# A new order of items in both attentions of a one-core, three-block model kernel, and finer waits for the row maxima

### Which function is being tuned?

```python
def differential_attention(q, k, v, lam):        # block 1, 4 heads with 2 maps each
    s = einsum(q, k) - slopes * dist ; s = where(causal, s, -inf)
    pr = softmax(s)
    w = pr[:, :, 0] - lam * pr[:, :, 1]
    return einsum(w, v)
def forgetting_attention(q, k, v, cum_log_f):    # block 1, 8 heads of 64
    s = einsum(q, k) + (cq - c_t) ; s = where(causal, s, -inf)
    return einsum(softmax(s), v)
```

### Which lines change?

The items are the same, with the same operands. Their order in each engine's queue is new, and is written out as a list of "if this iteration has it, item(step)". With `it` as the iteration, in parentheses the step:

- TensorE: turn 4 (it-2), scores 0 (it), turn 2 (it-2), turn 3 (it-2), scores 1 (it), values (it-3), turn 0 (it-1), turn 1 (it-1), scores 2 (it).
- ScalarE: exponential 6 (it-2), 0 (it-1), copy 2 (it-3), exponential 1 (it-1), copy 3 (it-3), exponentials 3, 5 (it-1), copies 0, 1 (it-2), exponentials 2, 7, 4 (it-1).
- VectorE: maxima 4, 7, 6 (it-1), copy (it-2), output (it-4), maxima 0, 1 (it), sums (it-1), maximum 3 (it), scaling of h=0 (it-1), maximum 5 (it), scaling of h=1 (it-1), maximum 2 (it).

So the turned tiles of a step now come in the order 0, 1, 4, 2, 3, and the maxima in the order 0, 1, 3, 5, 2, 4, 7, 6. The function `normalise` is split into `sums` and `scale`, and the helpers that count semaphores follow the new order. Every maximum, not only the first, now waits for turned tiles of step s-2, and only for those that read its own row block.

```diff
+        TURN_ORDER, COPY_ORDER, MAX_ORDER = (0, 1, 4, 2, 3), (0, 1, 2, 3), (0, 1, 3, 5, 2, 4, 7, 6)
+        def max_of_tile(n):
+            s, tile, h = n // 6, n % 6 // 2, n % 2
+            return max(max_of(s, j) for j in range(8) if SCORE_OF[j] == (tile, h))
...
                 def turn(s, i):
-                    n = turns_before(s) + i
-                    if i >= 2:
-                        copied(s, i - 2)
-                    elif s > first:
-                        copied(s - 1, turns(s - 1) - 2 + i)
-                    if i == 0:
-                        pe.wait_ge(sem("att_ready"), ready_before(s) + 1)
-                    elif i == 2 and turns(s) == 5:
-                        pe.wait_ge(sem("att_ready"), ready_before(s) + 2)
-                    last_tile = i == turns(s) - 1
+                    if i not in turn_order(s):
+                        return
+                    n = turn_number(s, i)
+                    if n >= turns_before(first) + 2:
+                        copied(n - 2)
+                    pe.wait_ge(sem("att_ready"), ready_before(s) + (2 if s >= N_DIFF and i >= 2 else 1))
+                    last_tile = i == 4
...
-                for s in range(first, last + 2):
-                    half = (turns(s - 1) - 1) // 2
-                    if s < last:
-                        scores(s, 0)
-                        scores(s, 1)
...
-                    if s >= first + 2:
-                        values(s - 2)
+                for it in range(first, last + 3):
+                    if first <= it - 2 < last:
+                        turn(it - 2, 4)
+                    if first <= it < last:
+                        scores(it, 0)
+                    if first <= it - 2 < last:
+                        turn(it - 2, 2)
+                    if first <= it - 2 < last:
+                        turn(it - 2, 3)
+                    if first <= it < last:
+                        scores(it, 1)
+                    if first <= it - 3 < last:
+                        values(it - 3)
+                    if first <= it - 1 < last:
+                        turn(it - 1, 0)
+                    if first <= it - 1 < last:
+                        turn(it - 1, 1)
+                    if first <= it < last:
+                        scores(it, 2)
...
-                    if j == 0 and s >= first + 2:
-                        dve.wait_ge(sem("att_turned"), turns_before(s - 1))
+                    if s >= first + 2:
+                        reads = [i for i in turn_order(s - 2) if i in ((0, 1) if h == 0 or s - 2 < N_DIFF else (2, 3))[0:qi + 1] or i == 4 and qi >= 2]
+                        dve.wait_ge(sem("att_turned"), max(turn_number(s - 2, i) for i in reads) + 1)
```

More of the change, by code:

```diff
@@ L1817, in copy @@
                     at, width = ((0, T), (T, T))[i % 2]
-                    n = turns_before(s) + i
                     act_(probT[:, s % 2, h, at:at + width], banks[n % 2][:, 0:width], ACT.Copy).then_inc(sem("att_copied_act"), 1)
[L1821 to L1834, removed]
+                for it in range(first, last + 3):
+                    if first <= it - 2 < last:
+                        expo(it - 2, 6)
+                    if first <= it - 1 < last:
+                        expo(it - 1, 0)
+                    if first <= it - 3 < last:
+                        copy(it - 3, 2)
+                    if first <= it - 1 < last:
+                        expo(it - 1, 1)
+                    if first <= it - 3 < last:
+                        copy(it - 3, 3)
+                    if first <= it - 1 < last:
+                        expo(it - 1, 3)
+                    if first <= it - 1 < last:
+                        expo(it - 1, 5)
+                    if first <= it - 2 < last:
+                        copy(it - 2, 0)
+                    if first <= it - 2 < last:
+                        copy(it - 2, 1)
+                    if first <= it - 1 < last:
+                        expo(it - 1, 2)
+                    if first <= it - 1 < last:
+                        expo(it - 1, 7)
+                    if first <= it - 1 < last:
+                        expo(it - 1, 4)
             def first_product(p):
@@ L2126, in copy @@
                 def copy(s):
-                    i = turns(s) - 1
-                    n = turns_before(s) + i
+                    n = turn_number(s, 4)
                     dve.wait_ge(sem("att_turned"), n + 1)
@@ L2146, in normalise @@
                         link(V.tensor_scalar(w[:, TT:2 * TT], w[:, TT:2 * TT], NEGLAM, None, ALU.mult))
[L2147 to L2155, removed]
                     if s >= N_FIRST:
@@ L2159, in normalise, with scale @@
                         link(V.tensor_tensor(wr, wr, GT[:, :, c:c + 2], ALU.mult))
-                    for h in range(2):
+                def scale(s, h):
+                    w = weight[:, s % 2, :]
+                    if s >= N_DIFF:
                         for qi in range(TT):
@@ L2163, in normalise @@
                         ins.then_inc(sem("att_ready"), 1)
[L2165 to L2174, removed]
+                    elif h == 0:
+                        for qi in range(TT):
+                            link(V.tensor_scalar(probs(s, 0, qi), probs(s, 0, qi), w[:, qi:qi + 1], None, ALU.mult), wait=False)
+                        scaled[s] = link.n[0]
+                    else:
+                        for qi in range(TT):
+                            dve.wait_ge(link.sem, scaled[s] - TT + qi + 1)
+                            ins = V.scalar_tensor_tensor(out=probs(s, 0, qi), in0=probs(s, 1, qi), scalar=w[:, TT + qi:TT + qi + 1],
+                                                         in1=probs(s, 0, qi), op0=ALU.mult, op1=ALU.add)
+                        ins.then_inc(sem("att_ready"), 1)
@@ new lines, in attention @@
+                scaled = {}
+                for it in range(first, last + 4):
+                    if first <= it - 1 < last:
+                        largest(it - 1, 4)
+                    if first <= it - 1 < last:
+                        largest(it - 1, 7)
+                    if first <= it - 1 < last:
+                        largest(it - 1, 6)
+                    if first <= it - 2 < last:
+                        copy(it - 2)
+                    if first <= it - 4 < last:
+                        output(it - 4)
+                    if first <= it < last:
+                        largest(it, 0)
+                    if first <= it < last:
+                        largest(it, 1)
+                    if first <= it - 1 < last:
+                        sums(it - 1)
+                    if first <= it < last:
+                        largest(it, 3)
+                    if first <= it - 1 < last:
+                        scale(it - 1, 0)
+                    if first <= it < last:
+                        largest(it, 5)
+                    if first <= it - 1 < last:
+                        scale(it - 1, 1)
+                    if first <= it < last:
+                        largest(it, 2)
```

45 lines of the change are left out of this document (26 added, 19 removed).

### What does the profiler show before the change?

One profiled execution on the slowest core, in us unless ns is written; L12 is line 12 of the kernel. 1 busy time (PEld: TensorE's weight loads), 2 busy tenths in 40 slices (PEclk: granted clock), 3 DMA queues, 4 the chain that ended last, 5 costly groups with the idle time before them and its releaser, 6 DMA issues.

```text
span 2927.0 us, 26009 instructions
## 1 busy us (share of the span) xinstructions
PE 2659.4 (91%) x9779; PEld 1576.2 (54%) x9779; DVE 1408.1 (48%) x2365; ACT 422.4 (14%) x944; POOL 681.1 (23%) x525
## 2 busy tenths in 40 slices
PE   6998889999999999999999999997677999779995
PEld 3444448888855443788887446443444444443332
DVE  3216458887643632687765223996665001321113
ACT  1004210000021320100001100101355000021111
POOL 2000017765400001345442030553000000013331
PEclk9998999999999999999999999999799999889998
DMA  3220027743232114233232233111000224159994
GB/s 107 77 79 1 15 75 226 217 129 87 65 94 68 58 51 101 58 85 89 73 87 77 74 96 87 32 29 44 0 1 1 65 75 163 58 227 379 374 359 177
DMA packets 345348, 304.23 MB, mean 104 GB/s; under 512 B 32284, under 2 KB 323025, under 8 KB 332511
## 3 DMA queue, kind: packets, MB, share of 16 engines
q1 hardware_dynamic: 325116, 260.18, 28.1%
q10 hardware_dynamic: 5136, 27.27, 2.9%
q0 software_dynamic: 14976, 15.15, 1.7%
HBM read 346.13 MB, written 16.78 MB: 124 GB/s over the span
## 4 chain that ended last, share of the span: by engine, by line
PE 79%; DVE 11%; ACT 5%; issue 3%; DMA 1%; SPq 0%; POOL 0%; DVEq 0%; POOLq 0%; ACTq 0%
PE bank L1467 32%; PE bank L1521 25%; PE bank L719 5%; ACT work L1773 4%; PE bank L741 3%; PE bank L1642 2%; PE bank L1487 2%; PE bank L1594 1%; PE bank L560 1%; PE bank L1624 1%; DMA big<-in_moe_w_down_dram,small 1%; DVE rinv L1982 1%; PE bank L1494 1%; DVE big L1112 1%; DVE xnT L1991 1%
## 5 line engine op out<-in xcount | busy, mean ns | idle before, releaser
L1467 PE MATMUL bank<-xnT,ring 128*128 128x512 f32 (+1 forms) x1376 | 604.4, 598 | 15.9 <-DVE xnT L1995 5.6
L1467 PEld LDWEIGHTS bank<-xnT,ring 128*128 128x128 f32 (+1 forms) x1376 | 260.3, 190 | 353.8 <-issue 342.5
L1467 PE MATMUL bank<-big,ring 128*128 128x512 f32 x640 | 276.6, 592 | 0.0
L1521 PE MATMUL bank<-xnT,ring 128*128 128x256 f32 x1024 | 254.0, 385 | 15.4 <-DVE xnT L1991 11.7
L420 POOL TENSOR_TENSOR work<-ring 128x512 f32<-128x512 f32 x32 | 44.0, 1374 | 887.4 <-DMA ring<-in_mlp_w_up_dram 700.8
L1521 PE MATMUL bank<-big,ring 128*128 128x256 f32 x1024 | 241.9, 379 | 0.0
L1521 PEld LDWEIGHTS bank<-xnT,ring 128*128 128x128 f32 x1024 | 195.9, 193 | 49.2 <-issue 16.7
L1521 PEld LDWEIGHTS bank<-big,ring 128*128 128x128 f32 x1024 | 194.6, 190 | 29.0 <-issue 2.9
L1773 ACT ACTIVATE work<-bank 128x512 f32<-128x512 f32 (+2 forms) x233 | 120.4, 546 | 587.8 <-PE bank L1467 294.2
L1467 PEld LDWEIGHTS bank<-big,ring 128*128 128x128 f32 x640 | 121.5, 190 | 152.6 <-issue 152.1
L1773 ACT ACTIVATE work<-work,nmax 128x512 f32<-128x512 f32 (+1 forms) x192 | 105.4, 552 | 319.9 <-DVE nmax L2123 319.5
(11 more groups left out here) (383 smaller groups left out, 3954.8 us busy)
## 6 DMA issues: line engine op xcount, KB each, us to landing
ring<-in_mlp_w_up_dram SPq DMA_DIRECT2D x64, 512.0 KB, 5.0
ring<-in_mlp_w_down_dram SPq DMA_DIRECT2D x64, 512.0 KB, 4.9
big<-in_moe_w_down_dram SPq DMA_DIRECT2D x32, 1024.0 KB
work<-in_ada_w_dram ACTq DMA_DIRECT2D x32, 768.0 KB, 4.4
ring<-in_w_in_dram SPq DMA_DIRECT2D x40, 512.0 KB, 3.8
big<-in_moe_w_gate_dram SPq DMA_DIRECT2D x16, 1024.0 KB
big<-in_moe_w_up_dram SPq DMA_DIRECT2D x16, 1024.0 KB
ring<-in_moe_w_gate_dram SPq DMA_DIRECT2D x16, 1024.0 KB
```

The costliest lines, as they stand in the source:

```text
L1467: ins = pe.matmul(bank[0:m, 0:n], w[:, q, :], rhs(k), start=(k == 0), stop=(k == total - 1))
L1521: ins = pe.matmul(product(r), left[r][:, kp, :], rhs(r, kp), start=(first and kp == kps[0]), stop=(last and kp == kps[-1]), skip_group_che ...
```

### What were the times without the change?

| what | us |
|---|---|
| time, median of 3 runs | 2933.25 (2933.12 to 2936.6) |
| the profiled execution's own time | 2928.68 |
| its span, first to last instruction | 2927.0 |
| first attention, first product to last result | 231.0 to 331.7 |
| second attention, first product to end of the last values product | 2076.3 to 2273.0 |

### What did the forecast say?

It took waits circling TensorE, VectorE and ScalarE in the second attention as the bound. Savings of 67.2 us there and 3.0 in the first attention made 70.2, giving 2858.5 or 2863 by base; forecast 2861 us, range 2850 to 2886.

### Did it help?

New time over old: 0.9828, so faster.

| | us |
|---|---|
| changed kernel, median of 5 runs | 2888.1 (2874.4 to 2890.35) |
| kernel before, median of the 5 runs on both occasions | 2935.85 (2933.12 to 2941.71) |
| ratio | 0.9828, 95% interval 0.9802 to 0.9854 |
| profiled execution, its span | 2874.4, 2872.7 |

The change makes the kernel 50 us faster (2935.85 x 0.0172), where 70 to 72 were forecast. Between the two profiled executions the difference is 54.3 us of span.

The account below looks back on a forecast made before the run.

Parts of the forecast that it names:

- The ring of waits: Second attention: TensorE, VectorE and ScalarE wait for each other, 11.92 us a step, over any engine's own work; reordering removes this.
- the swinging clock: Second attention: TensorE's clock keeps changing levels, share 0.83, 14 steps cost 17 us more, kernel 2878 us; chance 0.12.
- a new ring as the bound: Second attention: handovers between engines make a step 9.0 to 9.3 us, 14 steps 22 us more, 2883 us; chance 0.11.
- the half clock: Second attention: TensorE stays at its lower clock throughout, 14.6 us a step, kernel slower at 2964 us; chance 0.03.
- Three signs named in advance: Second attention's profile: steps 6.9 to 7.9 us, TensorE and VectorE both over 90% busy, exponentials' 98 us wait under 15.
- TensorE's step, 7.29 us: Second attention, TensorE's work per step at full clock: scores 1.93 + 0.45, turns 2.18, values 2.30, compressed product 0.43.
- 14 steps of 7.6: Second attention between its ends: 14 steps at 7.6 us each, 106.4 us, with step ends 7.3 and 8.0.
- filling: Start of the second attention, from scores 0 of step 8 to those of step 10: about 10.7 us.
- draining: End of the second attention, from where scores 0 of a 25th step would stand: 12.4 us.
- The added waits, 0.1 us a step: Second attention: maxima and turns now wait twice; handling this was taken to add 0.1 us to each step.
- The first attention, 3.0 us: First attention: 2 us earlier masked scores, less a 1.7 us stall, plus 2.7 us less idle; ends 0 and 6.
- The sum: Whole kernel: 67.2 us saved in the second attention plus 3.0 in the first, 70.2 us; forecast placed at 2861 us.

Follow-up runs that it names:

- the kernel with the old first order: Changed kernel with the order of before put back in the first attention only; median 2878.6 us, ratio 0.9810 to the kernel before.

### Why was the prediction right in its direction and 22 us too high in its gain?

**The ring of waits.** Right. The chain of the earlier trace rows was the limit, the new order removes it, and TensorE becomes the bound with the clock at 1.00. The values product takes 2.30 us in every step. None of the rivals took place in the second attention: not the swinging clock, not a new ring as the bound, and not the half clock. Three signs named in advance did not come: the steps are 8.76 and 7.70 us and not all within 6.9 to 7.9, VectorE is busy for 87% and not over 90, and the exponentials still wait for 25.1 us. All three fit a TensorE step that is longer than forecast.

**TensorE's step, 7.29 us.** This is the term that was mis-sized: it is 8.23. I took scores of tiles 0 and 1 as the one group of 1.93 us that they are in the old order, two turns as the 0.87 us that they cost behind another product on the whole array, and scores 2 as 0.45. In the new order these groups stand apart and alternate, and in the chain after they are 1.06 + 1.07, 1.02, 0.59 and 0.63. By group the step is 2.13 + 0.63 of scores, 1.02 + 1.02 + 0.59 of turns, 2.30 of values and 0.53 of the compressed product, 8.22 us. Two experiments price a change between kinds of product: 0.30 us for two where TensorE is never idle, 0.20 for one. The Trainium skill, "TensorEngine Tiling (Array Packing)", section "Key Properties", has the rule, that changing the tiling mode drains TensorE; by that rule the trace agrees, at 0.15 to 0.20 us a change. I had not counted the changes at all. The rows of before held it too: turns at 0.87 us stood there beside a pair of turns whose group took 1.02 from start to start.

**14 steps of 7.6.** The error of 0.63 us a step makes 8.8 us, filling was 11.6 and not 10.7 us, draining 12.6 and not 12.4. Together 129.5 becomes 139.4, against 139.6 measured. The 10.7 was also added up wrong: its parts as listed (1.15, 2.7, 0.5, 4.4, 0.4 for the sums, 2.46 for two scalings, 0.34 for two maxima) make 11.9.

**The added waits, 0.1 us a step.** Nothing: sixteen more of them did not show. As a part of the change, the finer waits brought 2.3 us.

**The first attention, 3.0 us.** It became 0.4 us longer. That the differential steps save nothing was right, though by luck in its working: 9.25 us was the distance of two of VectorE's maxima, while from scores 0 to scores 0 these three steps took 10.0, 11.7 and 8.7 us before, and 9.9, 10.1 and 10.2 after. Two terms failed. The first masked scores were to start 2 us earlier and started at 266.52, 0.4 us earlier; from the first scores of the attention to them it is 35.5 us in place of 35.8. The reason that shows is the one I had priced at 1.7 us a step: behind the combination stand turns 0 and 1, scores 2 and turn 4, and moving scores 2 ahead made the three steps 3.0 us shorter. From the first masked scores on, 2.7 us less idle time and 1.7 us of a new stall should have saved 1.0, but this part went from 64.8 to 65.5 us. The stall was only 0.8, idle before the turn at 276.63, and TensorE's idle time there fell from 3.3 to 2.0 us. But its busy time rose from 61.5 to 63.5: the values of a step now come an iteration later, so one values product of a differential head, 2.16 us, that stood ahead of the first masked scores stands behind them (from 266.45 us on there are 88 instructions of values, before the change 80; scores, masks and turns are as many as before). The step that failed is this: I counted it as saved where it left and not where it came back. What I left out altogether is the first masked step at the half clock, 19.2 us and not 13.5.

**The sum.** I forecast 72 us from the median of before, 2933.25, and 50.5 came. In the profiled pair it was 54.3 against the 70.2 of my sum. Of these 15.9 us missing, 10.1 are in the second attention, 3.4 in the first, and 2.7 in the stretch behind the second, which the change does not touch. Another 2 us I had added myself, by placing the forecast at 2861 where the median less 70.2 is 2863. The last 3.8 us lie between the pair and the timed runs, and their cause is open. The half clock in the first masked step could be a part: the profiled execution of the changed kernel, at 2874.4, was the fastest of its five by 11 us, and had no half clock there. But executions differ as much without it. The two profiles of the kernel with the old first order spent 100.6 us in the first attention both, and their spans are 2871.7 and 2888.2: of these 16.5 us, 9.7 lie between the attentions, 3.0 behind the second, 2.5 ahead of the first and 1.3 in the filling. Over all profiles the stretch between the attentions moved from 1743.7 to 1756.6 us and the last from 654.0 to 660.4.

### What carries over to other kernels?

When items are interleaved to hide latency, count the changes of shape on TensorE as well as the products. Take the time of a group from a place where its neighbours are those of the new order, and keep products of one shape together as far as the waits allow. A chain through three engines is worth breaking even then: it was 11.9 us a step against 7 to 9 of work. Where an engine is full, a new order gains nothing until that engine's own work is cut, and after the cut it can be what keeps the old ring from coming back.

### What did the runs show of the hardware?

- A change between products of different tile shape costs TensorE 0.15 to 0.20 us at full clock, also where it is never idle between them: two turns take 0.87 us behind a product on the whole array and 1.02 behind another shape, the compressed product 0.86 and 1.05, and one change taken out of a step saved 0.20.
- Two score products on the two halves of the array's rows take 1.06 us together as neighbours, and 1.05 each with a mask product between them.
- Sixteen waits a step on semaphores already met, ahead of TensorE's products, cost nothing measurable: 139.6 us for sixteen steps with them and without.
- TensorE's clock can stay at its half level through unbroken work: 0.50 over 265 to 277 us with TensorE busy 12.00 of 12.00 us, behind a stretch in which it was busy two thirds of the time. Four profiles with the same TensorE instructions in the first attention showed this (19.2 to 19.5 us for the first masked step) and two did not (13.5 us); what decides between them is open.
